# Expert weights as 2 MB of one expert in 16 KB pieces, used two by two

**Profiler page.** One profiled execution on the slowest core, in us unless ns is written; L12 is line 12 of the kernel. 1 busy time (PEld: TensorE's weight loads), 2 busy tenths in 40 slices (PEclk: granted clock), 3 DMA queues, 4 the chain that ended last, 5 costly groups with the idle time before them and its releaser, 6 DMA issues.

```text
span 1983.7 us, 16590 instructions
## 1 busy us (share of the span) xinstructions
PE 1749.8 (88%) x6849; PEld 884.8 (45%) x6849; DVE 506.8 (26%) x955; ACT 285.0 (14%) x453; POOL 17.7 (1%) x36
## 2 busy tenths in 40 slices
PE   7999999999599888999869999979959998899884
PEld 5884444478343323333234454436834332343321
DVE  1201011445601111111160171324461111111115
ACT  1012011333310000000010001233331000000000
POOL 1000000000000000000000000000000000000000
PEclk9999999999699999999979999989979999999998
DMA  6343433282389999999972433327338999999995
GB/s 230 138 170 127 170 127 127 86 327 96 127 337 410 421 422 421 419 421 421 421 299 85 145 110 127 127 85 271 111 127 323 410 421 421 421 422 421 421 421 214
DMA packets 121327, 535.82 MB, mean 270 GB/s; under 512 B 12916, under 2 KB 12952, under 8 KB 70568
## 3 DMA queue, kind: packets, MB, share of 16 engines
q1 hardware_dynamic: 120680, 530.59, 67.5%
q0 software_dynamic: 576, 4.19, 0.5%
HBM read 532.67 MB, written 2.10 MB: 270 GB/s over the span
## 4 chain that ended last, share of the span: by engine, by line
PE 57%; issue 28%; DMA 8%; DVE 5%; ACT 2%; SPq 1%; POOL 0%; DVEq 0%; POOLq 0%
PE ps L662 22%; PE ps L861 8%; PE ps L644 6%; PE ps L915 4%; DMA ring<-in_moe_w_down 4%; PE ps L684 3%; PE ps L686 3%; PE ps L685 3%; DMA ring<-in_moe_w_up 2%; DMA arena<-in_moe_w_up 1%; PE ps L614 1%; PE ps L841 1%; PE ps L1009 1%; PE ps L842 1%; PE ps L850 1%
## 5 line engine op out<-in xcount | busy, mean ns | idle before, releaser
L662 PE MATMUL ps<-ring,hT 128*128 128x512 f32 x1024 | 441.7, 592 | 0.0
L662 PEld LDWEIGHTS ps<-ring,hT 128*128 128x128 f32 x1024 | 194.0, 190 | 239.9 <-issue 239.6
L1640 DVE TENSOR_TENSOR arena<-ps,arena 128x512 f32<-128x512 f32 x128 | 83.0, 685 | 412.9 <-PE ps L851 412.9
L861 PE MATMUL ps<-arena,hT 128*64 128x512 f32 x768 | 180.3, 625 | 8.3 <-issue 5.0
L915 PE MATMUL ps<-ring,arena 128*64 128x512 f32 x768 | 169.6, 594 | 9.2 <-DMA ring<-in_moe_w_down 9.2
L861 PE MATMUL ps<-arena 128*64 128x512 f32 x512 | 114.9, 596 | 21.5 <-DMA arena<-in_moe_w_up 10.7
L861 PE MATMUL ps<-ring,arena 128*64 128x512 f32 x512 | 114.5, 596 | 10.2 <-DMA ring<-in_moe_w_up 5.7
L861 PEld LDWEIGHTS ps<-arena,hT 128*64 128x64 f32 x768 | 57.3, 144 | 122.9 <-issue 120.2
L644 PE MATMUL ps<-hT,ring 128*128 128x256 f32 x512 | 110.8, 379 | 0.0
L1201 ACT ACTIVATE y_hi<-ps 128x512 fp32r<-128x512 f32 x64 | 36.5, 596 | 508.3 <-PE ps L851 266.6
L915 PEld LDWEIGHTS ps<-ring,arena 128*64 128x64 f32 x768 | 55.3, 137 | 120.7 <-issue 99.6
(11 more groups left out here) (278 smaller groups left out, 1420.8 us busy)
## 6 DMA issues: line engine op xcount, KB each, us to landing
arena<-in_moe_w_gate SPq DMA_DIRECT2D x48, 2048.0 KB, 18.3
ring<-in_moe_w_down SPq DMA_DIRECT2D x48, 2048.0 KB, 22.1
arena<-in_moe_w_up SPq DMA_DIRECT2D x32, 2048.0 KB, 20.5
ring<-in_moe_w_up SPq DMA_DIRECT2D x32, 2048.0 KB, 20.8
ring<-in_ab_w_in SPq DMA_DIRECT2D x24, 2048.0 KB, 7.9
ring<-in_moe_w_gate SPq DMA_DIRECT2D x16, 2048.0 KB, 20.7
arena<-in_moe_w_down SPq DMA_DIRECT2D x16, 2048.0 KB, 20.6
ring<-in_c_w_in SPq DMA_DIRECT2D x16, 2048.0 KB, 8.1
```

The source lines that it names most:

```text
L662: last = nc.tensor.matmul(tile(stage, i)[:, :], hT[:, 8 * u + k, tt * P:(tt + 1) * P], w[:, k, :], start=(u + k == 0), stop=(u == 1 and k ...
L861: last = nc.tensor.matmul(ps[bank][e * CAP:(e + 1) * CAP, :], xc(k)[:, at:at + CAP], w[:, e, kk, :], start=(k == 0), stop=(k == KT - 1), s ...
L1640: v.tensor_tensor(d, ps[6 + tt][:, :], d, ALU.add).then_inc(s["drained"][tt], 1)
```

**Starting point.**

| what | us |
|---|---|
| median of three runs (1986.45 to 1988.65) | 1986.65 |
| the profiled execution, its own time | 1986.05 |
| its span in the profile | 1983.7 |
| TensorE busy with matmuls | 1749.8 (88%) |
| VectorE busy | 506.8 (26%) |
| ScalarE busy | 285.0 (14%) |
| q1, the queue of the loads, as a share of 16 DMA engines | 67.5%, 530.59 MB |

**Computes.**

```python
def moe_ffn(x, router_w, router_bias, w_gate, w_up, w_down):
    ...
    hg = jnp.einsum('btd,edf->btef', x, w_gate)      # w_gate: 16 experts x 2048 x 512, per layer
    hu = jnp.einsum('btd,edf->btef', x, w_up)        # w_up:   16 experts x 2048 x 512
    h = (jax.nn.silu(hg) * hu).astype(f32) * comb[..., None]
    return jnp.einsum('btef,efd->btd', h.astype(x.dtype), w_down)   # w_down: 16 experts x 512 x 2048
```

**Patch.** From a layer's second pair on, a step's load holds half of one expert's gate, up or down weights (16 KB per partition in one piece) in place of a quarter of two experts (8 KB pieces). Steps go in twos, one for each expert of the pair: gate half 0, up half 0, gate half 1, up half 1, down half 0, down half 1. TensorE waits for both steps of a two, works on both experts in turns as before, and then counts `step_used` up by two. The 16 gathers of a group's first pair come eight by eight ahead of the projections, except in the layer's first pair. ScalarE's wait ahead of silu goes to the sixth step, where gate is complete. The first pair of each layer is loaded and used as before.

```diff
+            def one_expert(lay, e, st):
+                w, half = ((gate_w, up_w)[st // 2 % 2], st // 4) if st < 8 else (down_w, st // 2 % 2)
+                one = w[lay, e + st % 2] if isinstance(e, int) else w[lay, bass.ds(e + st % 2, 1)].rearrange("e p f -> (e p) f")
+                return one[:, half * SLOT:(half + 1) * SLOT]
+
             def load_step(lay, e, x, st):
                 if not (isinstance(x, int) and x == 0 and st < 6):
                     sp.wait_ge(M[lay]["step_used"], STEPS * x + st - 5)
-                sp.dma_start(step_slot(st).rearrange("p (e f) -> p e f", e=2), step_source(lay, e, st))\
-                  .then_inc(M[lay]["loaded"][st % 6], 16)
+                if isinstance(x, int) and x == 0:
+                    to, source = step_slot(st).rearrange("p (e f) -> p e f", e=2), step_source(lay, e, st)
+                else:
+                    to, source = step_slot(st), one_expert(lay, e, st)
+                sp.dma_start(to, source).then_inc(M[lay]["loaded"][st % 6], 16)
...
+                def project_halves(x, i, m, bank):
+                    st = 4 * m + 2 * bank
+                    w = []
+                    for e in range(2):
+                        pe.wait_ge(s["loaded"][(st + e) % 6], 16 * (2 * x + st // 6 + 1))
+                        w.append(step_slot(st + e).rearrange("p (k n) -> p k n", k=8))
+                    for kk in range(8):
+                        k = 8 * m + kk
+                        for e in range(2):
+                            at = (2 * i + e) * CAP
+                            last = nc.tensor.matmul(ps[bank][e * CAP:(e + 1) * CAP, :], xc(k)[:, at:at + CAP], w[e][:, kk, :],
+                                                    start=(k == 0), stop=(k == KT - 1), skip_group_check=True)
+                    last.then_inc(s["step_used"], 2)
+
+                def down_halves(x):
+                    for m in range(2):
+                        st = 8 + 2 * m
+                        w = []
+                        for e in range(2):
+                            pe.wait_ge(s["loaded"][(st + e) % 6], 16 * (2 * x + 2))
+                            w.append(step_slot(st + e).rearrange("p (j n) -> p j n", j=2))
+                        for j in range(2 * m, 2 * m + 2):
+                            for c in range(4):
+                                for e in range(2):
+                                    last = nc.tensor.matmul(ps[2 + c][e * CAP:(e + 1) * CAP, :], hT_e[:, j, e * CAP:(e + 1) * CAP],
+                                                            w[e][:, j % 2, c * BANK:(c + 1) * BANK], start=(j == 0), stop=(j == 3), skip_group_check=True)
+                        last.then_inc(s["step_used"], 2)
...
-                        project(x, i, m, 0)
-                        project(x, i, m, 1)
+                        if first and i == 0:
+                            project(x, i, m, 0)
+                            project(x, i, m, 1)
+                        elif m % 2 == 1:
+                            project_halves(x, i, m // 2, 0)
+                            project_halves(x, i, m // 2, 1)
...
                     if not (first and i == 0):
                         pe.wait_ge(s["y_ready"], 4 * x)
+                        down_halves(x)
+                        return
...
-                    act.wait_ge(s["step_used"], STEPS * x + 7)
+                    act.wait_ge(s["step_used"], STEPS * x + (7 if first and i == 0 else 6))
```

**After the run.** New time over old: 1.0048, so close to no change.

The changed kernel takes 1997.92 us (median of six runs, 1994.8 to 1999.99) beside 1987.71 us (six runs, 1986.45 to 1990.59) of the kernel before: a ratio of 1.0048, 95% interval 1.0035 to 1.0061. It is slower by about 10 us. The profiled executions have spans of 1996.1 and 1983.7 us.

A forecast was written before the change was run, and what follows sets the result against it. From pair 2 on the DMA engines bound the kernel. Lost time of 2 x (3.65 + 6 + 1) = +21 us (later end, dry queue, second pair), less 5 to 16 us of rate, gave 1998 us, range 1981 to 2010.

The forecast's parts named there:

- What bounds the stage: Pairs 2 to 8 of each layer: DMA engines set the pace, 4.98 us per 2 MB step against TensorE's 3.65 us.
- The dry queue: Pair gathering the second group's tokens: slots come free late, by twos; queue runs dry near 42 us, 6 us per layer.
- The later end: After each layer's last two loads: twice as many matmuls follow, one more step, 3.65 us per layer.
- The rate: Loads of pairs 2 to 8: 16 KB pieces reach 424 GB/s, 0.6% or 2.6 us per layer; up to 2% allowed.
- The way to the other side: Loads of pairs 2 to 8: over 3% faster (435 GB/s), 13 us per layer, near 1981 us; chance of faster 0.22.

**Why the prediction was right.**

The forecast was 1998 us, slower, from a sum of +21 us of lost time less 5 to 16 us of gained rate. Measured are 1997.92 us. The main cause of the slowdown is the coarser grain: two slots are given back at a time, behind blocks of twice as many matmuls and gathers eight by eight. With this grain alone, at the old pieces of 8 KB, the kernel took 2003.65 us, a ratio of 1.0092 to the kernel before; with the 16 KB pieces it is 1.0048.

- **What bounds the stage.** The step said that from pair 2 on the DMA engines set the pace, and that every idle microsecond of theirs moves the end. That held within the traces' scatter. Against the full rate of 428 GB/s, 2.6 + 7.6 us of transfer are missing in layer one and 2.6 + 6.9 us in layer two; with 3.44 us more after the last load of each layer that makes 26.6 us. Less 13.7 us of rate it is 13 us, beside 11.4 us by which the two stages of experts grew in the trace and 10 us between the medians. The sum is too large by 1.5 to 3 us, and where those are was not found; traces of kernels that differ only in how the load loop is written differ by up to 2.5 us.
- **The dry queue.** The step said that in the pair that gathers the second group's tokens the first two slots come free 18 us after the last issue and the third two 44 us after it, and that the queue runs dry near 42 us, for 6 us per layer. The trace shows 18.0 us, about 44 us, and almost nothing moved from 39 us after the issue on (49 GB/s from 815 to 820 us); 7.6 and 6.9 us were missing. The 42 us stood there with six slots of 29.9 us and no further working; by the trace it is 21.0 us in hand at the last issue and 19.6 us for the four loads issued after it, 41 us. At the second pair 2.6 us were missing, not 1. With the gathering pair and the next in the old form and the rest in 16 KB pieces, the kernel took 1987.49 us, ratio 1.0006, and 6.5 of the 11.4 us of the two stages came back. So the greater part of the loss is there. The rest of the drop in its trace lies between the two stages, where TensorE's work is the same, and is not to be put down to the queue.
- **The later end.** The step said one more step of 3.65 us per layer. It is 7.09 - 3.65 = 3.44 us. With only the last pair of each layer in the old form the ratio fell from 1.0048 to 1.0023, 5 us: two times 3.44 us less about 2 us of rate that those pairs lose again.
- **The rate.** The step drew a line through 2 KB and 8 KB pieces, got 424 GB/s for 16 KB (0.6%), and allowed up to 2%. Measured are 428, 1.7%: this term was mis-sized in its middle and inside its allowance. The piece of it that fell is the line. Its point for 2 KB came from slices of 3.25 us of a stage that loads in bursts; whether that point is off or the time of a piece does not follow a line was not tested.
- **What offset what.** The forecast took lost time and rate as independent. They are not: with 8 KB pieces at the same grain 14.7 us of transfer were missing, with 16 KB pieces 19.7. A faster load empties the same six slots sooner, so 5 of the 13.7 us went back. The mechanism was right; that the total came within 0.1 us is luck. The loss was underrated (26.6 us for 21) and so was the gain (13.7 us, where the middle of 5 to 16 is 10.5), and the two cancelled.
- **The way to the other side** that was named, 435 GB/s and 1981 us, did not come. That the higher rate is worth time shows at equal grain: 16 KB pieces took 1997.92 us, 8 KB pieces 2003.65. A kernel that keeps 16 KB pieces two by two in pairs 3, 4 and 7 only took 1982.16 us, ratio 0.9979, and is faster than the kernel before; but its two stages are only 1.7 us shorter in the trace, within the scatter, so how much of its 4 us is the rate's is not shown.

**What to carry to other kernels.**

Where a queue of loads sets the pace, take the stretches in which the consumer has other work, and add up what the queue has in hand at their start and what is issued on the way. Here that was 21 us outstanding and four loads of 4.9 us, some 41 us, against 43 us until the next slots came free. The longest time without any release was only 18 us and would not have told. A coarser grain of releases cost more here (26.6 us) than the better rate of larger pieces gave (13.7 us). Look for that at the irregular places (the first round, the round with extra work, the last one), not in the steady round, where the queue stayed at its full rate. Keeping the finer grain at those places alone made the kernel 0.2% faster than it was before.

**What the runs showed of the hardware.**

8 KB pieces moved at 421 GB/s and 16 KB pieces at 428, over stretches of 140 us with the engines busy throughout: 311 and 612 ns for a piece on each of 16 engines. The second 8 KB cost 301 ns, a rate of 435 GB/s over 16 engines, so about 10 ns go with a piece. That is an estimate from two rates and does not carry to smaller pieces: for 2 KB it gives 85 ns, and the full slices of the first projection show 81. The Trainium skill ("DMA: Bandwidth & Descriptors", Specifications) gives 435 GB/s as the ceiling of the fabric; the traces agree in that no stretch of 140 us moved more than 428. The same table gives about 358 GB/s as the HBM limit of one core, as half of what two cores share; here 421 to 428 GB/s came from HBM with the kernel on one core, so for that the measurement decides. No run here loads on two cores.

The stretch between the layers' experts, where none of the kernels differ in what TensorE does, took between 520.8 and 526.7 us in the eight kernels profiled. Part of the difference goes with TensorE's clock. In the windows from 1325 to 1425 us the granted clock was 0.86 to 0.91 in the five kernels with 524 us or more, and 0.93 to 0.95 in the three with 521. The same four matmuls show it, first in the kernel before, then in the one with the last pair put back:

```profile
1332.35 3.78 PE L1009 MATMUL ps<-arena 128*128 128x512 f32 x4 [0.69 <-ACT arena L1276]
```

```profile
1333.76 1.98 PE L1059 MATMUL ps<-arena 128*128 128x512 f32 x4 [0.69 <-ACT arena L1326]
```

They run at the lower of the clock's two levels in the one and at the higher in the other; in both TensorE had sat idle for 6.67 us shortly before. Why the clock came back sooner in the three kernels was not tested. A difference of 4 us between two profiles of this kernel needs the timed runs beside it, and the same stage of both traces.
